# Keeping the silu tiles of x and running the scan over the groups behind the last x tile of a decoder step

## The chip, the cores and the metric

One Trainium2 chip, all eight cores. Every core runs the same program on its own 32 prompt tokens and its own sequence of 8 new tokens, and reads every weight. The metric is the time on the device in us, that of the core that ends last. About 0.5% can be told from no change.

## The reference, cut to what matters

One layer in float32: a combined projection, two mixers side by side, an MLP.

```python
u = rmsnorm(x, norm_pre_mix)
z, xbc, dt_raw, glu = split(u @ w_in)              # 2048 | 3072 | 32 | 4096 columns
xbc = silu(causal_depthwise_conv(xbc))             # width 4; splits into x (2048), B and C (4 groups of 128)
y, h_new = ssd_scan(x, softplus(dt_raw + dt_bias), -exp(a_log), B, C, h0)   # 4 groups of 8 heads
g = group_rmsnorm((y + d_skip * x) * silu(z))
conf = silu(layernorm(causal_depthwise_conv(glu[:, :2048] * sigmoid(glu[:, 2048:]))))   # width 31
x = x + rmsnorm(concat(g, conf) @ w_out)
x = x + rmsnorm(relu(rmsnorm(x) @ w_up) ** 2 @ w_down)
```

The states after the last token and the last inputs of both convolutions are outputs too.

## The kernel before, in words

**A stream of weight pieces.** All weights are cut into 232 pieces of 128 x 2048 words, 1 MiB each, used in one fixed order. Places 0 to 31 are the gated unit's columns, 32 to 39 take turns between B and C, 40 to 87 follow the string `TURNS` (X a tile of 128 columns of x, Z a quarter of a block of 512 columns of z, C a quarter of a block of the conformer's half of W_out), 88 to 103 are the scan's half of W_out ("ssd pieces"), 104 to 167 W_up, 168 to 231 W_down. Before, the x pieces stand at 40, 43, 46, 47, 50 and so on up to 77.

**Slots.** A piece lies in a slot of 2048 words. `RAW_SLOTS` lists the slots, each with the range of places in which it may be used, since most share their memory with something else; `ring` (lines 93 to 104) gives each piece the slot that was used longest ago. Before, six slots serve until place 20, seven until 37, six until 82; behind the last x tile come eight more (AFTER_X, over the operand xhi and xlo that only x pieces read) and two (FROM_SSD). SyncE issues all loads in order (lines 351 to 393): before load i it waits until the piece that had the slot is used (line 362), which the last matmul on it signals (`used`).

**Precision.** Pieces of the gated unit, of B and of x are multiplied in three products of rounded halves: ScalarE rounds the piece into a buffer `whi` (`high`, line 488, `HI_SLOTS`, five, then four), VectorE subtracts to get the rest in place (`low`, line 702), TensorE multiplies (lines 1126 to 1128 and 1203 to 1205: 48 matmuls for a tile of x, over 264 tokens). All other pieces go through four float32 matmuls each (lines 1235 and 1248).

**Order.** Every engine runs one hand-written loop over the places, and steps that are not pieces are hung on a place (`if i == ...`). For an x piece at place i: ScalarE's `xproj_out` copies the product out and signals `xe_done` in iteration i+3, VectorE's `xconv` (line 832) convolves in its iteration i+3, ahead of `low` of that iteration, ScalarE's `xsilu` writes one of three buffers `xc` in i+4, and TensorE transposes that at once (lines 1209 to 1222). Four such tiles in PSUM make a group of the scan.

**The scan of a group** goes between VectorE (D), TensorE (T) and ScalarE (S): D `group_in` (weighs x by decay and step, lines 876 to 894); T `group_states` (inner product and chunk state, line 1269); D `group_inner` and S a copy of the state; T `group_own` (line 1286); D `group_states`; T `group_offsets` (line 1295); D `group_out`; then D the gate with z (line 1013), S its mean square and root, D the scaling, T four transposes, D the tile `ssd` that the ssd pieces read. Before, each step hangs on a place some 5 to 17 behind the group's last x tile, among other pieces. One buffer each, `hs_new` and `hp_new`, holds a group's new states until GpSimd has stored them (lines 411 to 414). `X_RES_BACK` loads the input tokens again into a slot's memory for the residual, on SyncE (line 393).

**After it** the ssd pieces are accumulated into four PSUM banks, the norms run, and 128 pieces of the MLP follow.

## Time and profile before

| what | us |
|---|---|
| median of 3 runs (832.76 to 836.98) | 834.85 |
| the profiled execution, its own time | 834.24 |
| its span, slowest core | 832.5 |
| spans of the eight cores | 824.4 to 832.5 |
| TensorE busy, share of the span | 648.9, 78% |
| VectorE busy | 299.6, 36% |
| ScalarE busy | 191.5, 23% |
| bytes moved, mean rate | 252.56 MB, 303 GB/s |

Times within the execution count from the first instruction of the core that took longest. A wait is put down to what ended it; L385 is the line in which SyncE issues a load. DMA engines are shared by all queues, so a rate is that of all transfers of the core together.

### The profile page before, as it was taken

The numbers are of one execution on the slowest core, as the hardware profiler recorded it, in microseconds if no ns is written. First come the engines' busy times: TensorE is split into PE (matmuls) and PEld (weight loads), VectorE is DVE, ScalarE is ACT, GpSimd is POOL, SyncE is SP. The second block draws the span as 40 slices with busy tenths as digits, with TensorE's granted clock in tenths as the row PEclk, the third lists the DMA queues.
The fourth block names the chain that finished last, engine by engine and source line by source line (L and its number), as shares of the span: only waits on it lengthen the run. The fifth ranks groups of instructions, "written<-read, shape, count | busy, mean of one in ns | idle before, by whom it ended". The sixth has DMA issues, their size and how long they took to land.

```text
span 832.5 us, 7951 instructions; the slowest of 8 cores (824.4 to 832.5 us)
## 1 busy us (share of the span) xinstructions
PE 648.9 (78%) x3276; PEld 314.6 (38%) x3276; DVE 299.6 (36%) x442; ACT 191.5 (23%) x302; POOL 14.6 (2%) x33
## 2 busy tenths in 40 slices
PE   2899988999979998997759767777677656666665
PEld 1456654877765775731113222222222111111111
DVE  4689999989656656262021000000000000000002
ACT  4696854333333232130021000000000000000001
POOL 0100000100000000001000000000000000000000
PEclk9999899999999999999997999999999999999999
DMA  9999995779737977899999999999999999999995
GB/s 250 328 340 328 319 309 189 252 251 291 236 118 235 296 287 222 280 311 299 344 347 339 343 328 346 342 342 336 335 349 346 340 333 340 348 342 334 339 342 179
DMA packets 37632, 252.56 MB, mean 303 GB/s; under 512 B 4436, under 2 KB 4564, under 8 KB 7972
## 3 DMA queue, kind: packets, MB, share of 16 engines
q1 hardware_dynamic: 36124, 247.01, 88.4%
q0 software_dynamic: 1472, 5.04, 2.1%
q8 instruction: 26, 0.43, 0.2%
q14 instruction: 10, 0.08, 0.0%
HBM read 249.21 MB, written 3.01 MB: 303 GB/s over the span
## 4 chain that ended last, share of the span: by engine, by line
DMA 51%; PE 5%; DVE 1%; issue 1%; SPq 1%; ACT 1%; DVEq 0%; ACTq 0%
DMA raw<-in_w_stream 51%; PE ps L1248 2%; PE ps L1235 1%; ACT squares L655 1%; SPq L389 1%; SPq L393 0%; DVE wlo L705 0%; PE ps L1203 0%; DVE x_res L1053 0%; DVE tmp L1085 0%; PE ps L1204 0%; PE ps L1205 0%; PE ps L1283 0%; PE ps L1428 0%; DVE tmp L1033 0%
## 5 line engine op out<-in xcount | busy, mean ns | idle before, releaser
L1248 PE MATMUL ps<-raw,hid 128*40 128x512 f32 x512 | 126.3, 607 | 68.6 <-DMA raw<-in_w_stream 68.6
L1235 PE MATMUL ps<-raw,xn 128*64 128x512 f32 x512 | 126.8, 622 | 47.7 <-DMA raw<-in_w_stream 46.9
L705 DVE TENSOR_TENSOR wlo<-raw,whi 128x2048 fp32r<-128x2048 f32 x51 | 115.9, 2284 | 9.2 <-ACT whi L493 9.0
L493 ACT ACTIVATE whi<-raw 128x2048 fp32r<-128x2048 f32 x51 | 97.2, 1911 | 34.0 <-DMA raw<-in_w_stream 33.8
L1203 PE MATMUL ps<-xhi,whi 128*128 128x264 f32 x320 | 93.8, 293 | 11.1 <-DVE wlo L705 11.1
L1204 PE MATMUL ps<-xlo,whi 128*128 128x264 f32 x320 | 91.5, 286 | 0.0
L1205 PE MATMUL ps<-xhi,wlo 128*128 128x264 f32 x320 | 91.5, 286 | 0.0
L1248 PEld LDWEIGHTS ps<-raw,hid 128*40 128x40 f32 x512 | 28.2, 117 | 165.8 <-DMA raw<-in_w_stream 95.4
L1235 PEld LDWEIGHTS ps<-raw,xn 128*64 128x64 f32 x512 | 34.2, 140 | 127.1 <-DMA raw<-in_w_stream 59.7
L1081 DVE TENSOR_TENSOR hid<-hrelu 128x160 f32<-128x160 f32 x16 | 5.2, 325 | 194.3 <-ACT hrelu L682 194.3
L1203 PEld LDWEIGHTS ps<-xhi,whi 128*128 128x128 f32 x320 | 61.0, 191 | 22.2 <-DVE wlo L705 17.7
L1033 DVE TENSOR_TENSOR tmp<-ps,post_mlp 40x512 f32<-40x512 f32 x4 | 2.8, 688 | 183.8 <-ACT squares L655 183.7
L1126 PE MATMUL ps<-whi,xhi 128*70 128x512 f32 x128 | 55.3, 432 | 10.5 <-DVE wlo L705 9.6
L1204 PEld LDWEIGHTS ps<-xlo,whi 128*128 128x128 f32 x320 | 61.1, 191 | 0.3 <-issue 0.2
L1205 PEld LDWEIGHTS ps<-xhi,wlo 128*128 128x128 f32 x320 | 60.8, 190 | 0.0
L655 ACT ACTIVATE squares<-ps 40x512 f32<-40x512 f32 x8 | 4.7, 592 | 227.9 <-PE ps L1248 227.4
L1128 PE MATMUL ps<-wlo,xhi 128*70 128x512 f32 x128 | 53.8, 420 | 0.0
L1127 PE MATMUL ps<-whi,xlo 128*70 128x512 f32 x128 | 53.8, 420 | 0.0
L1248 PE MATMUL ps<-raw,ssd 128*40 128x512 f32 x128 | 33.3, 651 | 16.1 <-DMA raw<-in_w_stream 15.9
L682 ACT ACTIVATE hrelu<-ps 128x160 f32<-128x160 f32 x16 | 4.9, 303 | 148.8 <-PE ps L1438 148.8
L1235 PE MATMUL ps<-raw,xu 128*64 128x512 f32 x160 | 38.3, 604 | 0.0
L849 DVE SCALAR_TENSOR_TENSOR xacc<-xe,xp,xacc 128x267 f32<-128x267 f32 x60 | 29.8, 497 | 2.1
(217 smaller groups left out, 548.4 us busy)
## 6 DMA issues: line engine op xcount, KB each, us to landing
raw<-in_w_stream SPq DMA_DIRECT2D x228, 1024.0 KB, 32.4
raw<-in_w_stream SPq DMA_DIRECT2D x16, 256.0 KB, 11.9
xt<-in_x_all SPq DMA_DIRECT2D x1, 1024.0 KB, 16.0
hst<-in_st_ssm POOLq DMA_DIRECT2D x4, 256.0 KB, 5.6
hs_out<-hs_new POOLq DMA_DIRECT2D x4, 256.0 KB, 8.8
hp_out<-hp_new POOLq DMA_DIRECT2D x4, 256.0 KB, 10.3
xt<-in_x_all SPq DMA_DIRECT2D x1, 768.0 KB, 7.0
x_res<-in_x_all SPq DMA_DIRECT2D x2, 320.0 KB
```

The costliest lines, as they stand in the source:

```text
L493: act.activation(whi[HI_SLOT[i]][:], raw[s][:], ACT.Copy).then_inc(hi_done, 1)
L655: act.activation(squares[:], src, ACT.Square, accum_out=stat[0:MINE, col + n:col + n + 1]).then_inc(signal, 1)
L705: dve.tensor_tensor(wlo[s][:], raw[s][:], whi[HI_SLOT[i]][:].bitcast(F32), ALU.subtract).then_inc(low_done, 1)
L849: last = dve.scalar_tensor_tensor(out=out[:, 0:XOUT], in0=e[:, k:k + XOUT], scalar=xp[:, t, k:k + 1], in1=out[:, 0:XOUT], op0=ALU.mult, op ...
L1126: pe.matmul(out, xhi[:, k, GLU_AT:TOK], hi[:, cols], start=k == 0, stop=False)
L1127: pe.matmul(out, xlo[:, k, GLU_AT:TOK], hi[:, cols], start=False, stop=False)
L1128: last = pe.matmul(out, xhi[:, k, GLU_AT:TOK], lo[:, cols], start=False, stop=k == KT - 1)
L1203: pe.matmul(out, hi[:, cols], xhi[:, k, :], start=k == 0, stop=False)
L1204: pe.matmul(out, hi[:, cols], xlo[:, k, :], start=False, stop=False)
L1205: last = pe.matmul(out, lo[:, cols], xhi[:, k, :], start=False, stop=k == KT - 1)
L1235: last = pe.matmul(ps[at:at + TILE, bank, :], stands[:, k, :], w[:, n * BLK:(n + 1) * BLK], start=k < 2, stop=k >= KT - 2)
L1248: last = pe.matmul(ps[at:at + MINE, n, :], stands[:, k, :], w[:, n * BLK:(n + 1) * BLK], start=first, stop=final)
```

## The change

The string of turns spreads the x tiles evenly. The silu of all sixteen x tiles is kept in `xs`; until the last x tile is through TensorE, none of them is transposed and no step of the scan stands in any queue. From there each engine has its steps written out in a list: the four groups one after the other, with the rest of the conformer's pieces and the ssd pieces in between on TensorE. The memory is laid out anew: five slots serve throughout, `xhi` and `xlo` give four slots and the scan's operands behind the last x tile, and two of the four long-lived `whi` buffers become slots from place 48 (AFTER_HI), so that two are left for the x pieces. `hs_new`, `hp_new` and `xw2` become two each. The z blocks alternate between two PSUM banks, the four conformer blocks get a bank each, and the mix is accumulated in two banks, both halves of each. Steps of the conformer's convolution and layer norm move to later places. The residual's load and the post weights go to GpSimd's queue, `post_mix` and `post_mlp` with semaphores of their own. The wait ahead of the FROM_SSD slots is for the stores of `hs_out` alone.

```diff
-TURNS = 4 * "XZZXZZX" + "XCCXCCXCCXCC" + 8 * "C"
+TURNS = 8 * "XZZ" + 4 * "XCC" + 4 * "XC" + 4 * "C"
...
-ALWAYS, GLU, BEFORE_SSD = (0, Q_END), (0, Q_BC), (0, Q_SSD + 7)
-AFTER_X, FROM_SSD = (X_PIECES[-1] + 6, Q_END), (Q_UP - 4, Q_END)
-BEFORE_Y, AFTER_CONV = (Q_GLU + 21, X_PIECES[4] + 5), (X_PIECES[4] + 10, X_PIECES[-1] + 5)
-RAW_SLOTS = 4 * [ALWAYS] + [BEFORE_SSD, GLU, BEFORE_Y, AFTER_CONV] + 8 * [AFTER_X] + 2 * [FROM_SSD]
-HI_SLOTS = 4 * [ALWAYS] + [GLU]
+ALWAYS, GLU, BEFORE_SSD = (0, Q_END), (0, Q_BC), (0, Q_SSD + 9)
+LAST_X = X_PIECES[-1]
+AFTER_X, FROM_SSD = (LAST_X + 11, Q_END), (Q_UP + 6, Q_END)
+AFTER_DT, AFTER_CONV = (Q_GLU + 21, Q_END), (Q_XZ + 23, Q_END)
+HI_EARLY, AFTER_HI = (0, Q_BC + 6), (Q_XZ + 8, Q_END)
+RAW_SLOTS = 5 * [ALWAYS] + [BEFORE_SSD, AFTER_DT] + 2 * [AFTER_HI] + [AFTER_CONV] + 4 * [AFTER_X] + 2 * [FROM_SSD]
+HI_SLOTS = 2 * [ALWAYS] + 2 * [HI_EARLY] + [GLU]
...
-X_RES_BACK = Q_SSD + 14
...
+CONV_AT = (17, 19, 23, 26, 27, 29, 30, 33, 35, 37, 39, 41, 43, 45, 47, 50)
...
+        xs = place("xs", [P, KT, TOK], at=xs_at)
...
+        hs_new = [place(f"hs_new{n}", [P, BLK], at=at) for n, at in enumerate(hs_at)]
+        hp_new = [place(f"hp_new{n}", [P, BLK], at=at) for n, at in enumerate((e_at + BLK, xs_at + 8 * TOK + BLK))]
...
+        raw_at += [slot_c, x_res_at, slot_h, hi_at[2], hi_at[3], a, hi_at[0], hi_at[1], over_x, over_x + PW,
+                   scan_at, scan_at + PW]
+        hi_at += [b_at]
...
-        def conf_bank(b):
-            return xbank(GROUPS + KT - 2) if b == 2 else 5
-        def gate_at(b):
-            return x_end[3] + (1, 4, 8, 14)[b]
+        CONF_BANK = (2, 3, 5, 0)
+        def z_bank(b):
+            return 5 - b % 2
...
-                elif RAW_SLOTS[s] == BEFORE_Y:
+                elif RAW_SLOTS[s] == AFTER_DT:
                     sp.wait_ge(dt_mm, 1)
+                elif RAW_SLOTS[s] == AFTER_HI:
+                    sp.wait_ge(used, last_hi(2 + s - RAW_SLOTS.index(AFTER_HI)) + 1)
                 elif RAW_SLOTS[s] == AFTER_CONV:
                     sp.wait_ge(conv_done, KT)
                 elif RAW_SLOTS[s] == FROM_SSD:
-                    sp.wait_ge(hs_out_done, 16 * GROUPS)
-                    sp.wait_ge(hp_out_done, 16 * GROUPS)
-                    sp.wait_ge(xc_trans, GROUPS + KT)
-                    sp.wait_ge(yoff_mm, GROUPS)
-                    sp.wait_ge(g_root, GROUPS)
+                    for n in range(2):
+                        sp.wait_ge(hs_out_done[n], 32)
                 elif RAW_SLOTS[s] == AFTER_X:
-                    sp.wait_ge(used, X_PIECES[-1] + 1)
+                    sp.wait_ge(used, LAST_X + 1)
                     sp.wait_ge(xu_done, 1)
...
-                if i == X_RES_BACK:
-                    sp.wait_ge(used, last_in(BEFORE_SSD) + 1)
-                    sp.dma_start(x_res[:], x_all[PRE:TOK, :]).then_inc(x_in[2], 16)
...
+            def load_state(g):
...
             def store_states(g):
                 pool.wait_ge(states_done, g + 1)
-                pool.dma_start(hs_out[:, g * BLK:(g + 1) * BLK], hs_new[:]).then_inc(hs_out_done, 16)
-                pool.dma_start(hp_out[:, g * BLK:(g + 1) * BLK], hp_new[:]).then_inc(hp_out_done, 16)
...
-                if i == Q_SSD + 9:
...
+                pool.dma_start(hs_out[:, g * BLK:(g + 1) * BLK], hs_new[g % 2][:]).then_inc(hs_out_done[g % 2], 16)
+                pool.dma_start(hp_out[:, g * BLK:(g + 1) * BLK], hp_new[g % 2][:]).then_inc(hp_out_done[g % 2], 16)
...
+            pool.wait_ge(ln_done, 1)
+            load_state(0)
+            pool.wait_ge(xconv_done, GROUPS + KT)
+            load_state(1)
+            pool.wait_ge(c_raw, 1)
+            pool.dma_start(raw_out, xrow[:]).then_inc(raw_stored, 16)
+            store_states(0)
+            pool.wait_ge(yoff_mm, 1)
+            load_state(2)
+            store_states(1)
+            pool.wait_ge(yoff_mm, 2)
+            load_state(3)
+            store_states(2)
+            pool.wait_ge(wmat_done, GROUPS)
+            pool.wait_ge(g_done, 3)
+            pool.dma_start(post_mix[:], npost[:, 0, :]).then_inc(post_mix_in, 16)
+            store_states(3)
+            pool.wait_ge(used, last_in(BEFORE_SSD) + 1)
+            pool.dma_start(x_res[:], x_all[PRE:TOK, :]).then_inc(x_back_in, 16)
+            pool.wait_ge(yoff_mm, GROUPS)
+            pool.wait_ge(y_done, GROUPS)
+            for n in range(2):
+                pool.wait_ge(hp_out_done[n], 32)
+            pool.memset(xn[:, :, MINE:TILE], 0.0).then_inc(xn_zero, 1)
+            pool.wait_ge(g_trans, GROUPS)
+            pool.dma_start(post_mlp[:], npost[:, 1, :]).then_inc(post_mlp_in, 16)
...
-                if j >= 3:
-                    act.wait_ge(xc_trans, j - 2)
-                src, out = xacc[j % 2], xc[j % 3]
-                act.activation(out[:, 0:SEQ], src[:, 0:SEQ], ACT.Silu)
-                last = act.activation(out[:, SEQ:TOK], src[:, XOUT - SMP:XOUT], ACT.Silu)
+                src = xacc[j % 2]
                 if j < GROUPS:
+                    if j >= 3:
+                        act.wait_ge(xc_trans, j - 2)
+                    act.activation(xc[j % 3][:, 0:SEQ], src[:, 0:SEQ], ACT.Silu)
+                    act.activation(xc[j % 3][:, SEQ:TOK], src[:, XOUT - SMP:XOUT], ACT.Silu)
                     act.activation(bch[:, j, 0:OWN], src[:, PRE:SEQ], ACT.Silu)
-                    last = act.activation(bch[:, j, OWN:MINE], src[:, XOUT - SMP:XOUT], ACT.Silu)
-                last.then_inc(xc_done, 1)
+                    act.activation(bch[:, j, OWN:MINE], src[:, XOUT - SMP:XOUT], ACT.Silu).then_inc(xc_done, 1)
+                else:
+                    if j == GROUPS:
+                        act.wait_ge(v_stored, 32)
+                        act.wait_ge(v_trans, 4)
+                    t = j - GROUPS
+                    act.activation(xs[:, t, 0:SEQ], src[:, 0:SEQ], ACT.Silu)
+                    act.activation(xs[:, t, SEQ:TOK], src[:, XOUT - SMP:XOUT], ACT.Silu).then_inc(xc_done, 1)
...
+            xproj_out(GROUPS + KT - 2)
+            xsilu(GROUPS + KT - 2)
+            xproj_out(GROUPS + KT - 1)
+            xsilu(GROUPS + KT - 1)
+            conf_copy(2)
+            state_copy(0)
+            state_copy(1)
+            gate_square(0)
+            conf_copy(3)
+            state_copy(2)
+            gate_square(1)
+            state_copy(3)
+            gate_square(2)
+            gate_square(3)
...
+            def cb_mask():
+                dve.wait_ge(cb_mm, 1)
+                dve.tensor_tensor(cbm[:], ps[0:MINE, 7, 0:GROUPS * MINE].rearrange("p (t n) -> p t n", t=GROUPS),
+                                  upto2.unsqueeze(1).to_broadcast([MINE, GROUPS, MINE]), ALU.mult
+                                  ).then_inc(cbm_done, 1)
...
-                dve.wait_ge(xc_trans, 4 * g + 8)
+                dve.wait_ge(xs_trans, g + 1)
                 if g == 0:
-                    dve.wait_ge(v_stored, 32)
                     dve.wait_ge(l_done, 1)
-                    dve.wait_ge(cb_mm, 1)
...
                 dve.wait_ge(state_mm, g + 1)
-                dve.wait_ge(r_done, 1)
-                dve.tensor_tensor(yt[1][:], x2[:], ps[0:MINE, 7, :], ALU.add).then_inc(inner_done, 1)
+                dve.wait_ge(grp_done, g + 1)
+                dve.tensor_tensor(yt1[:], x2[:], ps[0:MINE, 7, :], ALU.add).then_inc(inner_done, 1)
                 dve.wait_ge(hst_in[g % 2], 16 * (g // 2 + 1))
-                if g:
-                    dve.wait_ge(hs_out_done, 16 * g)
-                    dve.wait_ge(hp_out_done, 16 * g)
-                dve.tensor_tensor(by_head(hs_new[:]), by_head(hst[g % 2][:]), heads(edec[:, 5, :], P, g), ALU.mult)
+                if g == 0:
+                    dve.wait_ge(xc_done, GROUPS + KT)
+                if g >= 2:
+                    dve.wait_ge(hs_out_done[g % 2], 16)
...
+            xconv(GROUPS + KT - 2)
+            xconv(GROUPS + KT - 1)
+            group_in(0)
+            group_inner(0)
+            group_in(1)
+            group_states(0)
+            group_out(0)
+            gate_out(0)
+            group_inner(1)
+            gate_scale(0)
+            group_in(2)
+            group_states(1)
+            group_out(1)
+            gate_out(1)
+            ssd_tiles(0)
+            group_inner(2)
+            gate_scale(1)
+            group_in(3)
+            group_states(2)
+            group_out(2)
+            gate_out(2)
+            ssd_tiles(1)
+            group_inner(3)
+            gate_scale(2)
+            group_states(3)
+            group_out(3)
+            gate_out(3)
+            ssd_tiles(2)
+            gate_scale(3)
+            ssd_tiles(3)
...
-                if n == 0 and j >= GROUPS:
-                    if j == GROUPS:
-                        pe.wait_ge(b_done, 1)
-                    else:
-                        pe.wait_ge(grp_done, j // 4 - 1)
                 cols = slice(n * P, (n + 1) * P)
...
+            def group_transposes(g):
+                pe.wait_ge(xc_done, 2 * GROUPS + 4 * g)
+                if g:
+                    pe.wait_ge(grp_done, g)
+                else:
+                    pe.wait_ge(b_done, 1)
+                    pe.wait_ge(conf_done, 2)
+                    pe.wait_ge(sz_done, 4)
+                for n in range(4):
+                    cols = slice(n * P, (n + 1) * P)
+                    src = xs[:, 4 * g + n, :]
+                    pe.transpose(ps[:, 2, cols], src[:, 0:P], ident)
+                    pe.transpose(ps[:, 3, cols], src[:, P:SEQ], ident)
+                    last = pe.transpose(ps[0:MINE, 4, cols], src[:, PRE:TOK], ident)
+                last.then_inc(xs_trans, 1)
...
+            def ssd_pieces(first, end):
+                for k in range(first, end):
+                    if k == 0:
+                        pe.wait_ge(xe_done, GROUPS + KT)
+                        pe.wait_ge(conf_done, 4)
+                    if k % 4 == 0:
+                        pe.wait_ge(ssd_done, k // 4 + 1)
+                    row_piece(Q_SSD + k, ssd, k, lambda n: n // 2, k == 0, k == KT - 1, mix_mm)
...
+            group_transposes(0)
+            conf_piece(LAST_X + 1)
+            conf_piece(LAST_X + 2)
+            group_states(0)
+            group_transposes(1)
+            group_own(0)
+            conf_piece(LAST_X + 3)
+            group_offsets(0)
+            conf_piece(LAST_X + 4)
+            group_transposes(2)
+            group_states(1)
+            group_own(1)
+            conf_piece(LAST_X + 5)
+            group_offsets(1)
+            g_transposes(0)
+            ssd_pieces(0, 2)
+            group_states(2)
+            group_transposes(3)
+            group_own(2)
+            ssd_pieces(2, 4)
+            group_offsets(2)
+            g_transposes(1)
+            group_states(3)
+            ssd_pieces(4, 6)
+            group_own(3)
+            ssd_pieces(6, 8)
+            group_offsets(3)
+            g_transposes(2)
+            conf_folds()
+            ssd_pieces(8, 12)
+            g_transposes(3)
+            ssd_pieces(12, 16)
```

## Rows read from the trace of the kernel before

**Rows 1.** The windows view of three stretches: us, busy time of each engine, granted clock, DMA share, GB/s

```profile
179.00:350.00 171.00, 159.88 (x1081) 117.59 (x1080) 105.54 (x174) 54.37 (x100) 3.30 (x6) 0.99 0.76 247
...
445.00:815.00 370.00, 254.77 (x1111) 74.02 (x1108) 5.21 (x16) 14.40 (x32) 0.00 (x0) 0.99 0.99 341
...
815.00:832.50 17.50, 9.77 (x32) 2.31 (x32) 5.70 (x10) 3.03 (x9) 0.00 (x0) 0.89 0.44 146
```

**Rows 2.** The matmuls of x pieces (line 1203) from 179 to 350 us

```profile
L1203 PE MATMUL ps<-xhi,whi x256: 278/283/684, 179.0 to 349.1; 128*128 128x264 f32 x128
```

**Rows 3.** Waits of the load queue: us in total, times, longest

```profile
SPq L385 <- PE ps L1205: 142.8, 19, 21.7
```

**Rows 4.** Timeline, TensorE and VectorE: one cycle of an x piece and two others

```profile
332.58 0.39 PE L1203 MATMUL ps<-xhi,whi 128*128 128x264 f32 x1 [1.01 <-DVE wlo L705]
...
338.50 0.27 PE L1220 MATMUL ps<-cst,xc 128*128 128x128 f32 x1
...
338.92 3.65 PE L1235 MATMUL ps<-raw,conf 128*64 128x512 f32 x16
...
339.23 0.17 DVE L844 COPY xrow<-xe 128x6 f32<-128x6 f32 x1 [6.63 <-issue]
...
341.24 2.29 DVE L705 TENSOR_TENSOR wlo<-raw,whi 128x2048 fp32r<-128x2048 f32 x1
...
343.58 0.39 PE L1203 MATMUL ps<-xhi,whi 128*128 128x264 f32 x1 [1.01 <-DVE wlo L705]
```

**Rows 5.** Timeline, VectorE: the convolution of C and one of the conformer

```profile
189.88 0.30 DVE L860 COPY cext<-ps 128x140 f32<-128x140 f32 x1
...
193.40 1.19 DVE L766 TENSOR_TENSOR prod<-vx,cp 128x992 f32<-128x992 f32 x1
...
194.95 1.44 DVE L769 TENSOR_REDUCE vc<-prod 128x40 f32<-128x1240 f32 x1
```

**Rows 6.** Issues of DMA: count, size, us from issue to landing

```profile
hs_out<-hs_new POOLq DMA_DIRECT2D x4, 256.0 KB, 8.8
```

**Rows 7.** Timeline, VectorE and TensorE: the steps of the scan's last group

```profile
359.93 1.29 DVE L887 TENSOR_TENSOR xw<-ps,wdec 128x512 f32<-128x512 f32 x2 [0.46 <-PE ps L1222]
...
362.93 0.47 DVE L894 TENSOR_TENSOR wmat<-lmat,cbm 40x320 f32<-40x320 f32 x1
...
368.49 1.08 PE L1280 MATMUL ps<-xdt,wmat 40*40 40x64 f32 x16
...
369.51 1.98 PE L1283 MATMUL ps<-xw,bt 128*128 128x512 f32 x4
...
371.53 0.68 DVE L902 TENSOR_TENSOR yt<-x,ps 40x512 f32<-40x512 f32 x1 [4.20 <-PE ps L1283]
...
377.24 0.69 PE L1291 MATMUL ps<-xw,bt 32*128 32x512 f32 x1
...
378.49 0.69 DVE L914 TENSOR_TENSOR hs_new<-hs_new,ps 128x512 f32<-128x512 f32 x1 [5.08 <-PE ps L1292]
...
381.87 1.02 PE L1300 MATMUL ps<-hst,call 128*8 128x512 f32 x2
...
382.96 0.68 DVE L923 TENSOR_TENSOR yt<-ps,edec 40x512 f32<-40x512 f32 x1 [2.38 <-PE ps L1300]
...
384.47 0.68 DVE L1013 TENSOR_TENSOR y<-y,sz 40x512 f32<-40x512 f32 x1
...
385.29 0.33 DVE L1020 TENSOR_TENSOR ssd<-ps,cp 128x160 f32<-128x160 f32 x1
...
386.27 0.15 DVE L1016 RECIPROCAL stat<-stat 40x1 f32<-40x1 f32 x1 [0.65 <-ACT stat L542]
```

**Rows 8.** Loads issued between 178 and 300 us

```profile
DMA to landing us min/median/max: 5.1/7.9/15.6
```

**Rows 9.** The windows view around a pause of TensorE, columns as in rows 1

```profile
229.90:234.00 4.10, 0.00 (x0) 0.00 (x0) 4.00 (x7) 2.08 (x5) 0.00 (x0) 1.00 0.98 280
...
234.00:241.80 7.80, 7.69 (x51) 7.67 (x51) 2.26 (x2) 0.50 (x2) 0.00 (x0) 0.78 0.31 126
```

More of the change, by code:

```diff
@@ L199, in build @@
-        cs = place("cs", [P, BLK], at=a + 9056)
-        hst = [place(f"hst{n}", [P, BLK], at=a + 9568 + n * BLK) for n in range(2)]
-        hs_new = place("hs_new", [P, BLK], at=a + 10592)
-        hp_new = place("hp_new", [P, BLK], at=a + 11104)
-        b_at = a + 11616
-        bt = place("bt", [P, 3, BLK], at=b_at)
-        ssd = place("ssd", [P, KT, MINE], at=b_at)
-        c_at = b_at + 1536
+        conf_sum = [place(f"conf_sum{b}", [P, BLK], at=at) for b, at in
+                    enumerate((a + PW, a + PW + BLK, late0, a + PW + 2 * BLK))]
@@ new lines, in build @@
+        xs_at = a + 4120
+        vtok = place("vtok", [GTOK, D], at=xs_at)
+        sg = place("sg", [GTOK, BLK], at=xs_at + D)
+        stc = place("stc", [P, KT, HALO], at=xs_at + D + BLK)
+        xs = place("xs", [P, KT, TOK], at=xs_at)
+        y = [place(f"y{g}", [MINE, BLK], at=xs_at + 4 * TOK * g) for g in range(GROUPS)]
+        yt1 = place("yt1", [MINE, BLK], at=xs_at + BLK)
+        gjunk = place("gjunk", [MINE, BLK], at=xs_at + 4 * TOK + BLK)
+        tmp = place("tmp", [MINE, D], at=xs_at)
@@ L234, in build @@
[L234 to L243 removed]
+        l_at = c_at + 1592
@@ new lines, in z_silu, with conf_copy, state_copy @@
+            def z_silu(b):
+                act.wait_ge(z_fold, b + 1)
+                act.activation(sz[b][:], ps[0:MINE, z_bank(b), :], ACT.Silu).then_inc(sz_done, 1)
+            def conf_copy(b):
+                act.wait_ge(used, conf_end[b] + 1)
+                act.activation(conf_sum[b][:], ps[:, CONF_BANK[b], :], ACT.Copy).then_inc(conf_done, 1)
+            def state_copy(g):
+                act.wait_ge(state_mm, g + 1)
+                if g:
+                    act.wait_ge(yoff_mm, g)
+                act.activation(h0[:], ps[:, 6, :], ACT.Copy).then_inc(h0_done, 1)
@@ L545, in _, with gate_square @@
+            def gate_square(b):
+                act.wait_ge(g_done, b + 1)
+                if b:
+                    act.wait_ge(gn_done, b)
+                chain(act.activation(gjunk[:], y[b][:], ACT.Square, accum_out=stat[0:MINE, 6:7]))
+                root(stat[0:MINE, 7:8], stat[0:MINE, 6:7], 1.0 / GC, g_root)
+            for i in range(LAST_X + 1):
                 if i == 0:
@@ new lines, in gate_out, with gate_scale, ssd_tiles @@
+            def gate_out(b):
+                dve.wait_ge(sz_done, b + 1)
+                dve.wait_ge(y_done, b + 1)
+                dve.tensor_tensor(y[b][:], y[b][:], sz[b][:], ALU.mult).then_inc(g_done, 1)
+            def gate_scale(b):
+                dve.wait_ge(g_root, b + 1)
+                chain(dve.reciprocal(stat[0:MINE, 7:8], stat[0:MINE, 7:8]))
+                dve.tensor_scalar(y[b][:], y[b][:], stat[0:MINE, 7:8], None, ALU.mult).then_inc(gn_done, 1)
+            def ssd_tiles(b):
+                dve.wait_ge(g_trans, b + 1)
+                dve.tensor_tensor(ssd[:, 4 * b:4 * b + 4, :], ps[:, 5, 0:4 * MINE].rearrange("p (t n) -> p t n", t=4),
+                                  cp[:, 4 * b:4 * b + 4, R_SSD:R_SSD + 1].to_broadcast([P, 4, MINE]), ALU.mult
+                                  ).then_inc(ssd_done, 1)
@@ L991, in _ @@
                     dt_weights()
-                for g in range(GROUPS):
-                    if i == x_end[g] + (8, 8, 12, 10)[g]:
-                        group_inner(g)
-                    if i == x_end[g] + (10, 10, 14, 12)[g]:
-                        group_states(g)
-                    if i == x_end[g] + (13, 13, 17, 14)[g]:
-                        group_out(g)
-                    if i == x_end[g] + 5:
-                        group_in(g)
                 if i == Q_XZ + 3:
@@ L1237, in block_piece, with row_piece @@
                 last.then_inc(used, 1)
-            def row_piece(i, stands, k, first, final, done):
+            def row_piece(i, stands, k, bank, first, final, done):
                 w = raw[RAW_SLOT[i]]
@@ L1247, in row_piece @@
                         pe.wait_ge(tail_in[i - Q_TAIL][n], 16)
-                    last = pe.matmul(ps[at:at + MINE, n, :], stands[:, k, :], w[:, n * BLK:(n + 1) * BLK],
+                    last = pe.matmul(ps[at:at + MINE, bank(n), :], stands[:, k, :], w[:, n * BLK:(n + 1) * BLK],
                                      start=first, stop=final)
@@ L1399, in _ @@
                     cb_products()
-                for g in range(GROUPS):
-                    if i == x_end[g] + (8, 8, 12, 10)[g]:
-                        group_own(g)
-                    if i == x_end[g] + (11, 11, 15, 12)[g]:
-                        group_offsets(g)
-                    if i == x_end[g] + (6, 6, 10, 7)[g]:
-                        group_states(g)
-                if i == Q_XZ + 8:
+                if i == Q_XZ + 14:
                     pe.wait_ge(conv_biased, 2)
```

345 lines of the change are left out of this document (138 added, 207 removed).

## The prediction, made before the change was run

> **What bounds the kernel now.** I read the stretches first. From 445 to 815 us the DMA engines move 341 GB/s at a share of 0.99, while TensorE is busy 255 of 370 us; between 179 and 350 us they move 247 GB/s and TensorE is busy 160 of 171 us [rows 1]. So the kernel has a stage in which TensorE sets the pace and the weight stream waits, and after it a stage that runs at the stream's rate to the end. Loading catches nothing up there, so a microsecond in which the stream idles early comes back as a microsecond at the end. The stretch from 179 to 350 us is the stage of the 16 x pieces: the first one's matmuls start at 179.0 us, the last one's end just before 350 us [rows 2].
>
> Then I read why the stream waits there. The queue that issues loads waits longest at a time for matmuls of x pieces: 19 waits, 142.8 us, up to 21.7 us each [rows 3]. A load waits until the piece that had its slot is used. Counted through `ring`, piece i of this stage takes the slot of piece i-6. Six slots hold two x pieces or so, and when a small step of the scan makes TensorE wait, nothing is freed and loading stops.
>
> Last, the cycle of one x piece and two ordinary ones, where no scan step interferes: 332.58 to 343.58, 11.0 us, against 3 x 3.07 = 9.2 us to load three pieces of 1.05 MB at 341 GB/s. TensorE needs 6.3 us for the x piece and three transposes (from 338.50 on; 6.1 without them) and 3.65 for the other two, 1.9 each, then waits: the next x piece needs its low half, VectorE makes that after the convolution of the piece before, from 339.23 to 341.24, and takes 2.29 us for it [rows 4].
>
> **The change, part by part.** All sums are against the profiled execution: span 832.5 us, time 834.24 us, 0.6 below the median of 834.85.
>
> *The x stage.* I leave its start at 179.0. Moving convolutions of the conformer back frees about 3 us of VectorE before it, but TensorE's own work fills that stretch; bounds 0 and 1.5 us earlier, taken 0. The first cycle is 11.0 us: second x piece at 190.0. Then `c_convolve` (189.88 to 193.40, 3.5 us) and two convolutions of 2.9 us (193.40 to the end of the sum that starts at 194.95) stand on VectorE, as before, to 199.3 [rows 5]; with 2.2 for the x convolution and 2.2 for the low half the third x piece starts at 203.8. The ten cycles from there to place 76 have one x piece and two others each, and no scan step; what remains (`cb_mask`, the layer norm, at most 3.5 us at a time) fits into the 6 us in which VectorE waits for the x piece: 203.8 + 110 = 313.8. The last three pairs are XC. There `low` precedes the convolution it used to follow, so TensorE sets the pace: 6.1 + 1.9 = 8.0 us a pair. Last x piece used: 313.8 + 24 + 6.1 = 343.9, against 349.7 before (343.58 + 6.1). Call this zero.
>
> *The slots.* Piece i now takes the slot of i-7 from place 38, of i-9 from 50, of i-10 from 64 on. The two rounded-weight buffers that become slots leave two; `high` then waits for the x piece two back, which is long used, so this costs nothing; without that cover it would cost the 1.9 us of the rounding per x piece. At zero the loads through 91 have been issued, 92 to 96 can follow, and 140 pieces remain. Before, at 349.7, loads through 82 had been, and 149 remained.
>
> *What is moved behind it.* Three of the four state loads, all eight state stores (256 KB each), `raw_out`, `x_res` and the post weights now come after zero: 3.9 MB, against 2.1 MB after 349.7 before (the size of one: [rows 6]). So 146.8 + 3.9 = 150.7 MB remain: 442 us at 341 GB/s. On GpSimd's queue the state load of group 2 stands behind the stores of group 0 (ready at 16) and is asked for at 42, that of group 3 behind those of group 1 (32) and is asked for at 55.
>
> *The scan.* Its steps, from the last groups before [rows 7]: `group_in` 3.4 us (359.93 to the end of the product at 362.93); `group_states` on TensorE 3.0 (368.49, 369.51); `group_inner` 1.9 (three operations like the one at 371.53); `group_own` 1.1 (two matmuls from 377.24); `group_states` on VectorE 1.2 (two sums from 378.49); `group_offsets` 1.0; `group_out` 1.4 (382.96 to 384.4); gate 0.7 (384.47); its root 1.1 until 386.27; `ssd_tiles` 0.3 (385.29). Twelve transposes are 1.4, an estimate from the three between 338.50 and 338.92 [rows 4]. In the order written, from zero: x convolution to 2.7; `group_in(0)` to 6.1; states 9.2; own 11.7, in which VectorE goes on to `group_in(1)`, 14.6; state sums 15.9; offsets 16.9; out 18.3. Piece 86 and transposes come first, then states(1) 20.3 to 23.3, own(1) 25.2, piece 87 to 27.1. VectorE's `gate_scale(0)` stands before `group_in(2)` and waits for a root that ScalarE computes behind `state_copy(1)`: 27.0. `group_in(2)` to 30.4, sums 31.6, offsets 32.7, out, gate and tile 35.2: only now do ssd pieces 88 and 89 run, to 39.0. In the same way the tiles of group 1 are ready at 52.8, of group 2 at 67.1, of group 3 at 75.7; pieces 90 and 91 are used by 48.4, 92 and 93 by 58.6, 94 and 95 by 63.6, 96 to 99 by 74.9, 100 to 103 by 83.5.
>
> *What that costs the stream.* Loads 97 to 100 take slots of pieces 83 to 87 and come in time. 101 and 102 wait for 88 and 89, 103 and 104 for 90 and 91, 105 and 106 for 92 and 93. A lone load lands 5.1 us after its issue at the least [rows 8], 2 us more than its 3.07 of transfer. Laid end to end with the small transfers, the stream is out of work from 36 to 40, 46 to 51 and 59 to 62: 12 us, where TensorE runs after a pause at half clock as below, 9 where it doesn't. Two more pass at zero, when 92 waits for the last x piece. After 109 (slot free at 72) TensorE is behind the stream with full slots; nothing idles. The wait before piece 110 is now for stores alone; all later loads queue behind it. States 3 are ready at 61, a store lands in 8.8 us [rows 6]: 72, just in time.
>
> The clock: TensorE idle from 229.9 to 234.0 was granted 0.78 in the stretch that follows, at its two levels of 2.4 and 1.2 GHz, and spent 7.7 us on an x piece and its transposes instead of 6.3 [rows 9]. The scan has one pause like it, 27.1 to 31.6. I take 3 us for it (bounds 0 and 6: pieces 88 and 89 and what follows at full or at half clock); it is in the 12.
>
> *At no cost.* The mix in banks n // 2 pairs both halves of a bank, as the conformer pieces do at 1.9 us. `x_res` leaves the loads' queue for GpSimd's, behind the last stores, and is needed 10 us later; so is `post_mix`. Doubled `hs_new` and `hp_new` take the stores out of the chain; with one each, group 1 would wait 9 us. Until the up projection the ring of 16 (18 before) is deep enough: TensorE starts it at about 439, as now.
>
> *Sum.* 343.9 + 442 + 14 = 800 for the last byte. Before, 2.6 MB come after 815 us (146 GB/s over 17.5) [rows 1], so the last byte is at 822.5. The rest of the end is unchanged: 22.5 us less, 834.2 - 22.5 = 811.7, and by the median 812. Of the gain, nine pieces give 28 and the earlier x stage 6; the small transfers take 5, and the idle 5 more than before, where 158.3 MB (464 us) took from 349.7 to 822.5.
>
> **Rivals.** *The scan hides.* If steps overlap better than one after the other, ssd pieces come earlier and the 12 us vanish: 800. For it: my chain leaves VectorE idle 7 us before group 2's inner part. Against: TensorE's order is fixed.
>
> *The x stage keeps its pace.* Only four or so of the x pieces before had the clean 4.9 us between the end of one and the start of the next. If something adds 1.3 us to each of twelve cycles, zero comes at 360 and the time is 827. Against: what lengthened the others was the scan, which is gone.
>
> *Half clock all through the scan.* Two more of its pauses last 2 us or so (before 15.9 and 35.2). If each drops the clock like the one above, at 3 us, the time is 818. Against: the 1.0 us pause of every cycle leaves the x piece after it at 6.3 us [rows 4]. The Trainium skill, "TensorE: Matmul & The Clock Gate", section "HAM oscillation", is the rule behind this rival: it tells of a kernel in which the waits between short bursts drop the clock every time.
>
> *Slower: the scan's steps do not overlap.* Group 3 before took 24.4 us from `group_in` at 359.93 to its output at 384.4 [rows 7], and the four now follow one another: four at 24.4 from 2.7 on end at 100, not at 66. The ssd pieces then end 34 us later, and the stream idles as much more, for its slots hang on those pieces: 846. It turns to a loss once the idle exceeds 14 + 22.5 = 36 us. For it: one in-order TensorE queue, on which steps stand behind pieces. Against: then, pieces 85 to 90 waited for their loads in between; now they have landed.
> The Trainium skill, "Perfetto Trace Analysis", section "Optimization Strategy", advises interleaving stages that load different engines; the change draws the scan out of the x stage, and by that rule this rival is the likely one. The trace speaks against it here: interleaved, the scan brought the stream down to 126 GB/s behind its pause [rows 9].
>
> **How the numbers follow.** Forecast 0.57 (805 to 819, with the bounds of clock and start and a microsecond for each group), the hidden scan 0.14, the x stage 0.13, half clock 0.05, the slower rival 0.11. About 0.5%, 4 us, is what a measurement can tell: 0.05 of the x stage's case lies within it. Faster 0.57 + 0.14 + 0.08 + 0.05 = 0.84, the same 0.05, slower 0.11. From 800 to 829 leaves out 0.11 + 0.05 and 0.03 below: 0.19.
>
> **What would show it.** The x stage's first matmul near 179 and last near 344; 11.0 us per cycle; about 305 GB/s between; ssd pieces ending 84 us after it; short holes of the DMA engines 36 to 62 us behind it; 341 GB/s afterwards. An x stage that ends after 355, or ssd pieces that end over 100 us behind it, prove me wrong.

## The result, and the profile after

The changed kernel took 822.25 us (median of 4 runs, 820.73 to 824.24) against 834.34 for the kernel before (4 runs): ratio 0.9857, 95% interval 0.9827 to 0.9887. It is 12 us or 1.4% faster. The forecast was 812; 822 lies inside its range of 800 to 829. About half of the gain came, so the question is where the other half went.

Since both kernels move the same 252.5 MB, a difference in time is a difference in what the weight stream loses. The windows view of the kernel before, over its whole span (columns as in [rows 1]; the last number is GB/s):

```profile
0.00:179.00 179.00, 152.00 (x738) 98.30 (x739) 154.86 (x181) 104.62 (x122) 7.11 (x19) 0.94 0.88 286
179.00:349.70 170.70, 159.58 (x1078) 117.50 (x1077) 105.54 (x174) 54.37 (x100) 3.30 (x6) 0.99 0.76 247
349.70:440.00 90.30, 68.22 (x312) 20.84 (x310) 27.26 (x58) 15.09 (x40) 4.23 (x8) 0.94 0.98 319
440.00:832.50 392.50, 269.08 (x1153) 77.93 (x1152) 11.92 (x30) 17.43 (x41) 0.00 (x0) 0.98 0.97 332
```

The same view of the changed kernel:

```profile
0.00:179.00 179.00, 151.47 (x745) 98.76 (x746) 150.76 (x179) 105.25 (x123) 6.01 (x17) 0.95 0.88 291
179.00:344.00 165.00, 151.63 (x1008) 111.84 (x1008) 89.85 (x144) 53.00 (x98) 0.60 (x1) 0.99 0.92 297
344.00:434.00 90.00, 75.49 (x357) 27.69 (x355) 39.87 (x74) 10.35 (x26) 8.48 (x16) 0.89 0.84 264
434.00:818.90 384.90, 267.40 (x1170) 80.79 (x1170) 19.16 (x47) 22.93 (x57) 0.00 (x0) 0.98 0.98 332
```

Where the stream runs free it moves 341, so a stretch of t us at r GB/s loses t x (1 - r/341). Before: 28.9, 47.1, 5.8 and 10.4 us. After: 26.2, 21.3, 20.3 and 10.2. The sums, 92.2 and 78.0, differ by 14 us, and the spans by 13.6. The x stage gives 26 us; the stretch behind it, in which the scan now stands, takes 14.5 of them back. The second row after is the x stage, close to the forecast. The matmuls of its 16 x pieces, by line (ns of one at the least, the median and the most, first and last start):

```profile
L1266 PE MATMUL ps<-xhi,whi x256: 279/283/527, 178.2 to 344.0; 128*128 128x264 f32 x128
```

The third of the four rows shows two things that the second doesn't: a DMA share of 0.84 and a granted TensorE clock of 0.89. The page of the changed kernel shows both in slices 19 and 20 of 40 (369 to 409 us), where the stream moves 217 and 222 GB/s:

```profile
PEclk9989989999999999997897999999999999999998
DMA  9999987679999999897699999999999999999995
GB/s 273 323 315 342 343 295 250 218 261 305 299 288 325 309 292 281 262 327 217 222 297 324 341 350 344 326 345 343 349 329 334 348 346 350 322 347 347 341 327 180
```

TensorE's timeline in that stretch (the bracket is the pause ahead of an instruction and who ended it):

```profile
360.38 1.06 PE L1375 MATMUL ps<-h,call 128*32 128x512 f32 x1 [2.45 <-DVE hp_new L953]
360.39 1.88 PE L1376 MATMUL ps<-hst,call 128*8 128x512 f32 x2
...
377.42 1.06 PE L1375 MATMUL ps<-h,call 128*32 128x512 f32 x1 [4.40 <-DVE hp_new L953]
377.42 1.88 PE L1376 MATMUL ps<-hst,call 128*8 128x512 f32 x2
...
382.07 6.25 PE L1323 MATMUL ps<-raw,ssd 128*40 128x512 f32 x16 [2.16 <-DVE ssd L977]
...
401.11 1.90 PE L1356 MATMUL ps<-xdt,wmat 40*40 40x64 f32 x16 [1.18 <-issue]
402.94 3.78 PE L1359 MATMUL ps<-xw,bt 128*128 128x512 f32 x4
406.65 4.21 PE L1323 MATMUL ps<-raw,ssd 128*40 128x512 f32 x16
```

VectorE's timeline there, at its longest pause:

```profile
391.28 0.68 DVE L938 TENSOR_TENSOR yt<-x,ps 40x512 f32<-40x512 f32 x1 [9.47 <-PE ps L1359]
```

The same work at two lengths is the sign of the clock's two levels, 2.4 and 1.2 GHz. `group_offsets` took 1.02 us before [rows 7] and takes 1.88 here, behind pauses of 2.45 and 4.40 us. Two ssd pieces (88 and 89, 3.63 us later on) take 6.25, and the states of group 3 take 5.6 instead of 3.0. The ssd pieces end at 433.9, 89.4 us after the last x piece; 84 was forecast.

### The profile page after: what moved, and what is told of

Read it like the earlier page. It is cut to its first block, busy times and chain, and to the rows that moved or that the text cites. A ratio compares the mean times of both kernels' runs of the same rounds, so it can differ in the third digit from the quotient of the medians.

```text
span 818.9 us, 7926 instructions; the slowest of 8 cores (811.4 to 818.9 us)
## 1 busy us (share of the span) xinstructions
PE 646.0 (79%) x3276; PEld 319.1 (39%) x3276; DVE 299.6 (37%) x442; ACT 191.5 (23%) x302; POOL 15.1 (2%) x34
## 4 chain that ended last, share of the span: by engine, by line
DMA 39%; PE 16%; DVE 5%; issue 2%; ACT 1%; DVEq 0%; ACTq 0%; SPq 0%
DMA raw<-in_w_stream 39%; PE ps L1310 5%; PE ps L1323 4%; PE ps L1359 1%; PE ps L1266 1%; PE ps L1267 1%; PE ps L1268 1%; PE ps L1356 1%; DVE xw L923 1%; ACT squares L689 1%; PE ps L1375 0%; PE ps L1538 0%; PE ps L1376 0%; DVE xacc L883 0%; DVE x L928 0%
## 5 line engine op out<-in xcount | busy, mean ns | idle before, releaser
L1310 PE MATMUL ps<-raw,xn 128*64 128x512 f32 x512 | 122.5, 612 | 34.7 <-DMA raw<-in_w_stream 33.5
L878 DVE COPY xrow<-xe 128x6 f32<-128x6 f32 x20 | 3.4, 172 | 77.8 <-issue 72.6
## 6 DMA issues: line engine op xcount, KB each, us to landing
xt<-in_x_all SPq DMA_DIRECT2D x1, 1024.0 KB, 15.8
cst<-in_consts SPq DMA_DIRECT2D x1, 528.0 KB, 22.5
```

Of the source, the lines that this page charges most:

```text
L1310: last = pe.matmul(ps[at:at + TILE, bank, :], stands[:, k, :], w[:, n * BLK:(n + 1) * BLK], start=k < 2, stop=k >= KT - 2)
```

## The experiments

On the chips of the runs below the kernel before took 833.9 to 837.1 us, so the runs are compared by their ratio to it; 0.0012 is 1 us. The changed kernel's is 0.9857.

**Fill the pauses.** Matmuls whose result nobody reads stand ahead of the waits:

```diff
+            def keep_busy(n):
+                for _ in range(n):
+                    pe.matmul(ps[TILE:TILE + MINE, 4, :], fold[:, 0:MINE], bt[:, 0, :], start=True, stop=True)
...
+            keep_busy(4)
             group_offsets(1)
             g_transposes(0)
+            keep_busy(2)
             ssd_pieces(0, 2)
```

and in the same way 1 ahead of `group_states(0)`, 2 ahead of `group_offsets(0)`, 1 each ahead of `group_offsets(2)` and `group_states(3)`.

> Eleven plain matmuls (128x512, about 0.95 us each) into a PSUM corner that nothing reads stand ahead of the waits of the scan in which TensorE paused: one before the states of group 0, two before the offsets of group 0, four before those of group 1, two before the first ssd pieces, one before the offsets of group 2, one before the states of group 3. Theory (the pauses bring the half clock, and the work behind it is what the scan lost): offsets of groups 0 and 1 take 1.0 us instead of 1.88, ssd pieces 88 and 89 3.6 instead of 6.25, the states of group 3 3.0 instead of 5.5; the ssd pieces end 6 to 9 us earlier (81 to 84 us after the last x piece instead of 89.4) and the time falls by 5 to 8 us, to 814 to 817. Rival 1 (these instructions are long for another reason, reads that collide): they keep their lengths, the time stays within 2 us of 822 or rises by the filler. Rival 2 (the stream does not wait for the scan): they get short, the time stays at 822.

Ratio 0.9764 (0.9748 to 0.9781): 7.8 us faster than the changed kernel. TensorE's timeline in that run:

```profile
360.94 1.02 PE L1376 MATMUL ps<-hst,call 128*8 128x512 f32 x2
...
376.50 1.02 PE L1376 MATMUL ps<-hst,call 128*8 128x512 f32 x2
...
380.27 3.63 PE L1323 MATMUL ps<-raw,ssd 128*40 128x512 f32 x16 [0.53 <-DVE ssd L977]
...
396.70 1.05 PE L1356 MATMUL ps<-xdt,wmat 40*40 40x64 f32 x16 [0.20 <-issue]
397.69 1.98 PE L1359 MATMUL ps<-xw,bt 128*128 128x512 f32 x4
```

Every length is back, on all eight cores, and nothing else was changed. So the pauses made the work behind them slow, not a collision, and the stream does wait for the ssd pieces. All cores of the two profiled executions tell more. The end of the ssd pieces, in us after the core's last x piece:

```
core                    0     1     2     3     4     5     6     7
changed kernel       85.4  90.0  89.5  83.6  89.3  83.7  89.4  86.1
pauses filled        81.2  81.2  81.2  81.2  81.2  81.2  81.2  81.2
```

On two cores the half clock cost 2.5 us, near the 3 that the forecast took for it; on four it cost 8 to 9, and the time is that of the slowest core.

**Fill two pauses only**, the 4 and the 2 matmuls of the diff above.

> The changed kernel with plain matmuls in two of the pauses only: four before the offsets of group 1, two before pieces 88 and 89. If each pause lowers the clock for what follows it, offsets of group 1 take 1.0 and pieces 88 and 89 3.6 us, while the offsets of group 0 keep 1.88 and the states of group 3, behind pauses of 1.3 and 1.2 us, keep 5.5; the ssd pieces end 85 to 87 us behind the last x piece, the time falls by 2 to 5 us to 817 to 820. If the clock is a matter of the whole stretch, the states of group 3 get shorter as well, and the time comes near the 817 of all pauses filled.

Ratio 0.9803 (0.9790 to 0.9817), 4.5 us faster; the ssd pieces end 86.0 us after the last x piece. TensorE's timeline:

```profile
361.41 1.87 PE L1376 MATMUL ps<-hst,call 128*8 128x512 f32 x2
...
378.48 1.02 PE L1376 MATMUL ps<-hst,call 128*8 128x512 f32 x2
...
382.25 3.63 PE L1323 MATMUL ps<-raw,ssd 128*40 128x512 f32 x16 [0.52 <-DVE ssd L977]
...
398.68 1.85 PE L1356 MATMUL ps<-xdt,wmat 40*40 40x64 f32 x16 [1.19 <-issue]
400.45 3.78 PE L1359 MATMUL ps<-xw,bt 128*128 128x512 f32 x4
```

The two places that were filled are fast, the two that were not are as slow as in the changed kernel: a filled place is fast although others stay slow. (On cores 0 to 2 of this execution the offsets of group 0 and piece 86 were fast behind the same pause of 2.44 us: a pause left open isn't paid for on every core.)

**TensorE's order.** VectorE's 9.47 us end with `group_states(2)`, which stands behind two ssd pieces:

```diff
             g_transposes(0)
-            ssd_pieces(0, 2)
             group_states(2)
             group_transposes(3)
+            ssd_pieces(0, 2)
             group_own(2)
```

> TensorE's order alone: states of group 2 and transposes of group 3 stand ahead of ssd pieces 88 and 89 instead of behind them. Theory (the order written out makes VectorE idle 9.5 us for the inner part of group 2): states of group 2 run 36 us after the last x piece instead of 44, and partly fill the pause of 2.2 us; pieces 88 and 89 end where they did within 1.5 us, pieces 90 on come 5 to 7 us earlier, the ssd pieces end at 82 to 85 us instead of 89.4, the time falls by 4 to 7 us, to 815 to 818. Rival (VectorE's and ScalarE's order, the roots above all, hold the chain of group 2 anyway): the ssd pieces end within 2 us of 89.4 and the time stays within 2 us of 822.

Ratio 0.9810 (0.9794 to 0.9826), 3.9 us faster, just under the theory's 4 to 7. TensorE's timeline in that run:

```profile
380.51 1.89 PE L1356 MATMUL ps<-xdt,wmat 40*40 40x64 f32 x16 [0.98 <-issue]
382.33 3.78 PE L1359 MATMUL ps<-xw,bt 128*128 128x512 f32 x4
...
388.09 3.63 PE L1323 MATMUL ps<-raw,ssd 128*40 128x512 f32 x16
...
398.88 1.05 PE L1356 MATMUL ps<-xdt,wmat 40*40 40x64 f32 x16 [1.19 <-issue]
```

VectorE's timeline, its first step behind the states of group 2:

```profile
386.15 0.68 DVE L938 TENSOR_TENSOR yt<-x,ps 40x512 f32<-40x512 f32 x1 [4.72 <-PE ps L1359]
```

VectorE gets on 5 us earlier. Counted from the last x piece, the offsets of group 2 start at 52.2 us instead of 54.0, and, with the states of group 3 at full clock on this core, the ssd pieces end at 84.4 instead of 89.4. But the states of group 2 now run at half clock in the ssd pieces' stead, so pieces 88 and 89 end 3.4 us later and load 101 is issued at 390.1 instead of 385.7: part of the gain is paid back where the stream's first hole is.

**Low halves first.** VectorE's loop had the convolution of the x piece before ahead of the low half of the next:

```diff
-                if i - 3 in XPIECE:
-                    xconv(XPIECE[i - 3])
                 if i == 0:
                     first_low()
                 elif i in NTH:
                     low(i)
+                if i - 3 in XPIECE:
+                    xconv(XPIECE[i - 3])
```

> VectorE's order alone: the low half of an x piece is made ahead of the convolution of the x piece before it. Theory (the cycle is 11.0 us because the low half stands behind that convolution): TensorE no longer waits for a low half, the cycle of an x piece and two others falls to 9.7 to 9.9 us, the last x piece is used at 326 to 332 instead of 344.5, and the time falls by 10 to 16 us, to 806 to 812. Rival 1 (the stream is then the limit: loads at 341 GB/s, slots by slots): TensorE waits for loads, the last x piece comes at 335 to 340, the time falls by 4 to 9. Rival 2 (something else of VectorE or ScalarE takes its place): the cycle stays above 10.5 and the time within 4 us of 822.

Ratio 0.9664 (0.9644 to 0.9684), 16 us faster: the theory's. VectorE's timeline in the changed kernel, the convolution (its last three taps) and the low half:

```profile
277.74 1.56 DVE L883 SCALAR_TENSOR_TENSOR xacc<-xe,xp,xacc 128x267 f32<-128x267 f32 x3
279.21 2.29 DVE L739 TENSOR_TENSOR wlo<-raw,whi 128x2048 fp32r<-128x2048 f32 x1
```

VectorE's timeline in this run, the low half and the convolution:

```profile
261.48 2.29 DVE L739 TENSOR_TENSOR wlo<-raw,whi 128x2048 fp32r<-128x2048 f32 x1 [3.39 <-ACT whi L506]
...
266.14 1.56 DVE L883 SCALAR_TENSOR_TENSOR xacc<-xe,xp,xacc 128x267 f32<-128x267 f32 x3
```

TensorE's timeline in this run, from two ordinary pieces to the next two:

```profile
255.34 3.65 PE L1310 MATMUL ps<-raw,xu 128*64 128x512 f32 x16
...
264.96 1.51 PE L1310 MATMUL ps<-raw,conf 128*64 128x512 f32 x6
```

The low half is done at 263.8, while TensorE is still at the x piece before. A cycle takes 9.6 us here and 9.9 on the mean of nine (x pieces 49 to 76 start 89.4 us apart) against 11.0; the last x piece is used at 327.9. The wait that the prediction saw in [rows 4] was real, and this change left it there.

**The slots, late.** The three that come free in the x stage serve from piece 94 on instead of 48 and 63:

```diff
-AFTER_DT, AFTER_CONV = (Q_GLU + 21, Q_END), (Q_XZ + 23, Q_END)
-HI_EARLY, AFTER_HI = (0, Q_BC + 6), (Q_XZ + 8, Q_END)
+AFTER_DT, AFTER_CONV = (Q_GLU + 21, Q_END), (LAST_X + 13, Q_END)
+HI_EARLY, AFTER_HI = (0, Q_BC + 6), (LAST_X + 12, Q_END)
```

> The three slots that come free in the x stage (two rounded-weight buffers, one of the convolution) are first used at pieces 94 and 95 instead of 48 and 63: in the x stage piece i waits for i-7 instead of i-9 or i-10. The last x piece should still be used at 344 to 346. Then loads through 88 have been issued instead of 91, and 92 waits for piece 85, 13 us later. Theory A (as in the prediction's account, each piece loaded by then counts): 9 to 13 us slower than the changed kernel, 831 to 835. Theory B (until piece 103 the stream waits for ssd pieces to free slots, so that what was loaded earlier only waits longer): the holes behind piece 100 close, piece 101 is issued at 385 to 388 as now, and the time stays within 3 us of 822.

Ratio 0.9869 (0.9849 to 0.9889): 1 us, not to be told from none. The windows view of two stretches of the changed kernel:

```profile
380.00:400.00 20.00, 16.53 (x76) 6.16 (x76) 9.16 (x18) 1.50 (x4) 1.26 (x3) 0.82 0.56 170
400.00:420.00 20.00, 18.57 (x78) 6.35 (x80) 8.13 (x16) 2.52 (x7) 2.14 (x4) 0.83 0.77 245
```

The same of this run, and its x stage:

```profile
380.00:400.00 20.00, 16.38 (x92) 6.83 (x92) 10.19 (x19) 1.50 (x4) 1.07 (x2) 0.89 1.02 312
400.00:420.00 20.00, 19.69 (x90) 5.55 (x89) 6.76 (x14) 2.52 (x7) 2.55 (x5) 1.00 1.00 316
179.00:344.00 165.00, 151.67 (x1011) 111.87 (x1009) 90.55 (x146) 53.50 (x99) 0.60 (x1) 0.99 0.83 279
```

The x stage moves 279 GB/s instead of 297, and the holes at 380 to 420 are filled with what was not loaded before. The core shown is one on which little ran at half clock; on core 3, granted 0.81 and 0.83 in these two stretches, it is 331 and 304 GB/s, so the clock did not fill them. By cores, the stretch from the last x piece to the end of the span took (us):

```
ssd pieces end, after the last x piece     84 to 86 us       89 to 90 us
changed kernel                           468.3 to 471.4    472.9 to 475.9
slots late                               473.3 to 476.8    474.4 to 475.6
```

So in these two executions the slots were worth 5 us on cores with a fast scan and nothing on those with a slow one, which set the time of the changed kernel. With holes of 20 us behind it, earlier loading buys a longer hole.

**One slot fewer behind the last x piece** (three AFTER_X slots; 1 MB of the memory of `xhi` and `xlo` stays unused):

```diff
-RAW_SLOTS = 5 * [ALWAYS] + [BEFORE_SSD, AFTER_DT] + 2 * [AFTER_HI] + [AFTER_CONV] + 4 * [AFTER_X] + 2 * [FROM_SSD]
+RAW_SLOTS = 5 * [ALWAYS] + [BEFORE_SSD, AFTER_DT] + 2 * [AFTER_HI] + [AFTER_CONV] + 3 * [AFTER_X] + 2 * [FROM_SSD]
```

> The changed kernel with one of the four slots taken away that come free with the last x piece: loads through 91 are issued at that point as now, then 95 instead of 96 without a wait for a later piece, and each load from 96 on waits for the piece after the one it waited for (100 for 88, 101 for 89, 102 for 90). Theory B (the stream between the last x piece and the end of the ssd pieces gets what slots are freed): piece 100 is issued at 386 instead of 373, everything behind it one piece (3 us) or more later, the time rises by 2 to 5 us, to 824 to 828. Theory A (the stock at the last x piece sets the end): no change within 1 us.

Ratio 0.9883 (0.9860 to 0.9906): 2.2 us slower, with intervals that overlap, so the times alone decide nothing. The trace of the slowest core has load 100 issued 41 us after the last x piece instead of 29, and piece 109 landing 93.1 us after it instead of 87.5. That is theory B's hole, in its place; its price in time stays unsure.

**No stores of new states.** The eight DMAs of `store_states` and the waits for them are left out, and with them two outputs; the FROM_SSD load waits for the states themselves.

> The changed kernel without the eight stores of new states (256 KB each, 2.1 MB); these outputs are not written. Theory A (the prediction's sum: every byte behind the last x piece costs its transfer): 2.1 MB at 341 GB/s, 5 to 7 us less, 815 to 817. Theory B (they go out in the stretch in which the stream waits for slots): the holes get longer instead, loads are issued when they were, and the time falls by 0 to 2 us.

Ratio 0.9837 (0.9817 to 0.9856), 1.7 us faster at the most likely: theory B. The hole is deeper by what is no longer stored (157 GB/s against 170 above), and piece 101 is issued 40.6 us after the last x piece instead of 41.2. The windows view of that stretch:

```profile
380.00:400.00 20.00, 16.46 (x82) 6.48 (x80) 9.75 (x18) 1.50 (x4) 0.54 (x1) 0.83 0.43 157
```

**The three gains together**: low halves first, states of group 2 first, and matmuls in the pauses that are left.

> The three edits that made the changed kernel faster, together: low halves ahead of the convolutions, states of group 2 and transposes of group 3 ahead of pieces 88 and 89, and plain matmuls in the pauses (one before the states of groups 0, 2 and 3, two before the offsets of group 0, four before those of group 1). If the gains stand on different stretches they add up: last x piece used at 328 as with the low halves alone, ssd pieces ending 77 to 81 us behind it instead of 89 to 91, ratio to the kernel before 0.952 to 0.957, about 797 us. If with the earlier x stage the stream itself becomes the limit (no hole left to close), the ratio stays at 0.960 to 0.966.

799.57 us, ratio 0.9567 (0.9546 to 0.9588), 24 us below the changed kernel and the best of all. Alone the three gave 16, 4 and 8, so all but 4 us add up. The windows view of its whole span:

```profile
0.00:177.00 177.00, 150.81 (x734) 98.49 (x736) 148.99 (x175) 104.33 (x121) 5.99 (x17) 0.94 0.89 291
177.00:328.00 151.00, 151.00 (x1021) 111.26 (x1018) 92.32 (x148) 53.70 (x99) 0.60 (x1) 1.00 0.98 326
328.00:420.00 92.00, 81.62 (x402) 30.75 (x402) 48.16 (x94) 15.78 (x41) 8.44 (x16) 0.95 0.93 303
420.00:797.00 377.00, 260.83 (x1146) 77.01 (x1142) 10.91 (x26) 17.46 (x41) 0.00 (x0) 0.99 0.97 329
```

By the rule from above it loses 26.0, 6.6, 10.3 and 13.3 us, 56 in all against 78: 22 less, as the spans (797.0 and 818.9). The ssd pieces end 78.6 us after the last x piece.

**The same with the slots late.** With small holes the slots should be worth something:

> The three edits together, and the three slots of the x stage used late, as in the run slots_late. There the slots were worth 1 us, for the stream had holes of 15 to 20 us in the scan that took up what it was behind. With the three edits the stream moves 326 GB/s in the x stage and the holes are 6 us or so. If a piece loaded earlier counts as far as no hole follows, the slots are now worth the delay less the holes, 13 less 6, and what the shallower ring costs in the x stage: 5 to 12 us slower than the three edits, ratio 0.963 to 0.972. If the slots are worth nothing in any case: ratio within 0.003 of 0.9567.

Ratio 0.9668 (0.9654 to 0.9682), 8.4 us slower. Its x stage moves less, with TensorE as busy (windows view):

```profile
177.00:328.00 151.00, 151.00 (x1020) 111.26 (x1017) 92.44 (x148) 54.28 (x99) 0.60 (x1) 1.00 0.92 306
```

The ssd pieces end 78.6 us after the last x piece in both, but piece 109 lands at 419.2 instead of 408.9. The slots that were worth 1 us in the changed kernel are worth 8 with the three edits, whose scan runs at full clock on every core.

## Why the prediction was half right

**The x stage: right.** Start 178.2 for 179.0, third x piece at 203.0 for 203.8, 11.04 us per cycle for 11.0 (places 49 to 76), last x piece used at 344.5 for 343.9, loads through 91 issued by then, 297 GB/s for 305. That the end came so close was partly luck: the third x piece ran in part at half clock, 7.6 us instead of 6.1, and the next one came 12.6 us after it instead of 11.0, which the earlier start and shorter last cycles made up for. The low-first run shows that the cycle's cause was right too.

**The chain of the scan: right but for one term.** From the last x piece, `group_in(0)` ended at 6.0 us (6.1), the states at 9.2 (9.2), own at 11.5 (11.7), the sums at 15.8 (15.9). From there on it is late by what runs at half clock: offsets 0.9 twice, piece 86 0.6, transposes 0.2, pieces 88 and 89 2.6, states of group 3 2.6 and piece 92 0.6, 8.3 us in all on the core shown. The forecast took 3. This is **the step that failed**: "The scan has one pause like it, 27.1 to 31.6. I take 3 us for it (bounds 0 and 6: pieces 88 and 89 and what follows at full or at half clock)". On the slowest core there are four places, and 8.3 us; on cores 3 and 5 only the work behind the pause that was foreseen ran at half clock, for 2.5 us. Without the half clock the prediction's chain ends at 81 (84 less 3), and with the pauses filled it measured 81.2 on all cores.

The reason given against the rival, that the 1.0 us pause of every cycle leaves the x piece at 6.3, was true and did not carry: the pauses ahead of the slow work here are 2.2 to 4.4 us, or 1.3 and 1.2 close together. So the rival "Half clock all through the scan" (0.05; 818) was the mechanism on the cores that set the time, and its chance was far too small. The Trainium skill, "TensorE: Matmul & The Clock Gate", section "A second HAM failure mode: psum-queue depth-cycling", tells of a kernel whose short idle times between groups of matmuls make the clock go back and forth. The trace agrees here: with two pauses filled, the same two matmuls took 1.02 us behind a filled pause and 1.87 behind an open one, on the core shown.

**What it cost the stream: right in kind.** 5.4 us later ssd pieces (89.4 for 84) made 20.3 us of loss for 14. With 0.6 of the x stage that is 7 of the 9 us by which the span's gain of 13.6 falls short of 22.5. The other 2 are bytes: by the first two rows of the changed kernel 101.1 MB had moved by then, so 151.5 were still to come where the forecast counted 150.7 (piece 91 landed 1.6 us after the last x piece); 0.8 MB are 2 us.

**The account of the gain: wrong.** It gave 28 us to nine pieces loaded earlier and charged 5 for small transfers. The three pieces that the slots gave were worth 1 us, not 9, and half of the small transfers, 2.1 MB, 1.7 us at the most likely, not 6. Both fall into the holes that the scan makes, and cannot be added to them. That the rounded-weight buffers become slots is, in this kernel, a preparation and hardly a gain. That the gain came with the order of the pieces and of the scan is argued from what is left; no run changes that order alone.

**The other rivals.** The x stage quickened, and the scan did not hide. Its steps did overlap: the four groups ended 73 us after the last x piece, where one after the other gave 100 and the forecast had 66. For that slower rival the prediction named the Trainium skill, "Perfetto Trace Analysis", section "Optimization Strategy", by which interleaving such stages may help; here the measurement speaks the other way: with the scan taken out of the x stage, along with the change's other parts, the kernel is 1.4% faster. Interleaved, a pause of its chain had held the stream at 126 GB/s [rows 9].

## What to carry to other kernels

When a stream is the bound, cost each stretch by what the stream loses in it, t x (1 - rate/full rate), and check that the sum explains the time; an earlier load or a smaller transfer is worth something only where no hole follows that the load waits in anyway.
A chain of short steps over several engines has to be costed with each pause of TensorE and the clock behind it, on the slowest core; cheap matmuls ahead of the waits take that term away (7.8 us here).
Before moving a stage, look whether a mere order inside an engine's loop sets its cycle: the swap of two calls gave 16 us, more than the change itself.

## What the chip did that was not expected

The same pause was followed by either level of the clock. In the one profiled execution of the changed kernel all cores have the same pauses within 0.02 us. Behind the one of 2.44 us, the offsets of group 0 took 1.88 us on cores 1, 2, 4 and 6 and 1.02 on the other four (on core 0 the piece after them was slow, 3.51 for 1.94). Behind the one of 4.40, the offsets of group 1 took 1.88 on seven cores and 1.02 on core 7. Pieces 88 and 89, behind 2.16 more, were long on all eight (5.2 to 6.3). Behind 1.33 and 1.19 with 1.4 us of work between them, the states of group 3 took 5.6 us on cores 1, 2, 4, 6 and 7 and 3.0 on cores 0, 3 and 5. So a pause made half clock possible, not certain; what decides it on a core no run shows. With every pause filled (0.97 us left at the most) all of these ran at full clock on all eight cores, and the ends of the ssd pieces, 6.4 us apart before (83.6 to 90.0), agree within 0.1.
